# FFN input projections as seven block products in place of eight, with the first chunk's activations kept through DRAM

### What is the reference?

```python
D_MODEL, SEQ, DEC_BATCH, DEPTH, D_FF, CONV_WIDTH = 1024, 1024, 8, 2, 2816, 3

def causal_dwconv(x, prev, w):
    T = x.shape[1]
    xp = jnp.concatenate([prev.astype(x.dtype), x], axis=1)
    y = xp[:, 0:T] * w[0]
    for k in range(1, CONV_WIDTH):
        y = y + xp[:, k:k + T] * w[k]
    return y, xp[:, T:]

def conv_ffn(h, prev, w_in, conv_w, conv_b, w_out):
    a, v = jnp.split(h @ w_in, 2, axis=-1)
    a, buf = causal_dwconv(a, prev, conv_w)
    return (jax.nn.silu(a + conv_b) * v) @ w_out, buf

# in trunk, for each layer i, after its token mixer:
        h = rmsnorm(x, p['norm_ffn_pre'][i]) * (1 + sc2) + sh2
        o, buf = conv_ffn(h, ffn_prev[i], p['ffn_w_in'][i], p['ffn_conv_w'][i], p['ffn_conv_b'][i], p['ffn_w_out'][i])
        x = x + g2 * rmsnorm(o, p['norm_ffn_post'][i])
```

### Which lines change?

Feature tiles 0 and 1 of each layer are computed as before. For the other 20, tokens (516 + 516), K (512 + 512) and the pair of gate and value block form a 2 x 2 by 2 x 2 block product, computed with seven products of half size in Winograd's form of Strassen's scheme: `X1 X2 Y6 Y7 Y4 Z5 Z3`, each 4 K-tiles x 3 matmuls x 2 halves of 258 tokens. VectorE forms four sums of weight blocks per feature tile, ScalarE and VectorE split each of the seven weight operands, and four sums of activation blocks are formed and split once per layer. X, Y and Z accumulate in three pairs of PSUM banks; ScalarE and VectorE read them out between the products and add them into `p1_sb`, `a_sb` and `v2_sb`. The activation sums take the room of `act_hi` and `act_lo`, so chunk 0 of tiles 0 to 17 goes to DRAM too and is loaded and split again (groups of six tiles) when the last products have read the sums; tiles 18 to 21 are kept on the chip. `h_raw_rows` on ScalarE writes unsplit copies of the activations between the steps of the normalisation ahead of the FFN.

```diff
+HT = T // 2
+QT = HT // 2
+NPL = 2
+NF = KF - NPL
+KH = KD // 2
+OPS = ["Y6", "X2", "Z5", "Y7", "X1", "Y4", "Z3"]
+KEPT = 18
+PARTS_KEPT = [(0, 6), (6, 12), (12, 18)]
...
+        def fast_ps(op):
+            b = {"X": 0, "Y": 3, "Z": 6}[op[0]]
+            return ps[:, b:b + 2, 0:QT]
+
+        def halves(ap):
+            return ap.rearrange("p (z n) -> p z n", z=2)
+
+        def fast_raw(op, i):
+
+            a, v = fr[2 * (i % 2)], fr[2 * (i % 2) + 1]
+            return {"X1": a[:, 0:KH, :], "X2": a[:, KH:KD, :], "Z3": v[:, KH:KD, :], "Y6": op_raw["Y6"][:], "Y7": op_raw["Y7"][:],
+                    "Z5": t1_sb[:], "Y4": t4_sb[:]}[op]
+
+        def fast_h(op):
+
+            if op == "X1":
+                return h_hi[:, 0:KH, 0:HT], h_lo[:, 0:KH, 0:HT]
+            if op == "X2":
+                return h_hi[:, KH:KD, 0:HT], h_lo[:, KH:KD, 0:HT]
+            if op == "Y4":
+                return h_hi[:, KH:KD, HT:T], h_lo[:, KH:KD, HT:T]
+            if op == "Z3":
+                return h_hi[:, 0:KH, HT:T], h_lo[:, 0:KH, HT:T]
+            return s_hi[op][:], s_lo[op][:]
...
-            def store_g(stage, n):
+            def store_g(stage, n, kept):
                 for f in range(n):
+                    if stage != "sc" and f == KF - 1:
+                        d = 2 * (stage == "f1") + 1
+                        for u in range(2):
+                            pool.wait_ge(g_out[u], 8 * (UP0[stage] + KEPT))
+                        for i, op in enumerate(("Y6", "Z5", "Y7")):
+                            pool.wait_ge(pe_out, X_TURNS + d // 2 * NOP + fast_at(op, NF - 1) + 1)
+                            load_act(d, i)
                     pool.wait_ge(g_ready, UP0[stage] + f + 1)
-                    pool.dma_start(act_d[1:NU, :, f, :].rearrange("c p t -> p c t"),
-                                   g_sb[f % 2][:, UC:T].rearrange("p (c t) -> p c t", c=NU - 1)).then_inc(g_out[f % 2], 16)
+                    c0 = 0 if f < kept else 1
+                    pool.dma_start(act_d[c0:NU, :, f, :].rearrange("c p t -> p c t"),
+                                   g_sb[f % 2][:, c0 * UC:T].rearrange("p (c t) -> p c t", c=NU - c0)).then_inc(g_out[f % 2], 16)
...
+            def h_raw_rows(c, m, u, b):
+
+                k, bias, w = m % KH, b[:, m, 0:1], HT - UC
+                rest = r21 if m < KH else r22
+                if c == 0 and m < KH:
+                    act.activation(r11[:, k, 0:UC], u[:, m, :], ACT.Identity, bias=bias)
+                if c == 1:
+                    if m < KH:
+                        act.activation(r11[:, k, UC:HT], u[:, m, 0:w], ACT.Identity, bias=bias)
+                    act.activation(r21[:, k, 0:UC - w] if m < KH else r22a[:, k, :], u[:, m, w:UC], ACT.Identity, bias=bias)
+                if c == 2:
+                    act.activation(rest[:, k, UC - w:TP - HT], u[:, m, 0:PL], ACT.Identity, bias=bias)
+                    if k == 0:
+                        act.activation(rest[:, :, TP - HT:HT], u[:, m:m + KH, PL:UC], ACT.Copy)
...
+            def h_round(j, m, u, b, fast=False):
 
                 c = j % NU
                 act.wait_ge(u_ready, KD * j + m + 1)
                 if m == 0 and c == NU - 1:
                     act.activation(h_hi[:, :, TP:T], u[:, :, PL:UC], ACT.Copy)
                 n = UC if c < NU - 1 else PL
+                if fast and m:
+                    h_raw_rows(c, m - 1, u, b)
+                if fast and m == KD - 1:
+                    h_raw_rows(c, m, u, b)
                 act.activation(h_hi[:, m, c * UC:c * UC + n], u[:, m, 0:n], ACT.Identity, bias=b[:, m, 0:1]
                                ).then_inc(hh_ready, 1)
...
+                def op_split(op, i):
+                    if op in ("X1", "X2"):
+                        act.wait_ge(cols_in[2 * (i % 2)], MOD_COLS + 16 * (l * NF // 2 + i // 2 + 1))
+                    elif op == "Z3":
+                        act.wait_ge(cols_in[2 * (i % 2) + 1], MOD_COLS + 16 * (l * NF // 2 + i // 2 + 1))
+                    else:
+                        act.wait_ge(fs_ready, 4 * l * NF + fast_sum(op, i))
+                    if i:
+                        act.wait_ge(pe_out, X_TURNS + l * NOP + fast_at(op, i - 1) + 1)
+                    elif op in ("Z5", "Y4", "Z3"):
+                        act.wait_ge(w_done, blocks[n0 + 2 * NPL - 1].done)
+                    act.activation(op_hi[op][:], fast_raw(op, i), ACT.Copy).then_inc(act_out, 1)
+
+                def first_part(i):
+                    act.wait_ge(pe_out, X_TURNS + l * NOP + fast_at("X1", i) + 1)
+                    wait(act, dve_psum, MOD_PARTS + 5 * (l * NF + i - 1) + 4 if i else 0)
+                    act.activation(halves(p1_sb[:]), fast_ps("X1"), ACT.Copy).then_inc(act_psum, 1)
+
+                def first_half(i):
+                    act.wait_ge(pe_out, X_TURNS + l * NOP + fast_at("X2", i) + 1)
+                    act.wait_ge(conv_done, UP0[stage] + NPL + i)
+                    act.activation(halves(a_sb[:, 2:2 + HT]), fast_ps("X1"), ACT.Copy).then_inc(act_psum, 1)
...
+                for i in range(NF):
+                    more = i < NF - 1
+                    if more:
+                        op_split("X1", i + 1)
+                    first_part(i)
+                    op_split("Y4", i)
+                    op_split("Z3", i)
+                    if i:
+                        silu(NPL + i - 1)
+                    if NPL + i - 1 >= KEPT:
+                        gate_hi(stage, NPL + i - 1, kept_hi[3][:, NPL + i - 1 - KEPT, :])
+                    if more:
+                        op_split("Y6", i + 1)
+                    else:
+                        hi_to(b_down)
+                    first_half(i)
+                    if i == 0:
+                        sum_hi("Z3")
+                    if more:
+                        op_split("X2", i + 1)
+                        op_split("Z5", i + 1)
+                        op_split("Y7", i + 1)
+                hi_to(b_down + 1)
+                for n in range(3):
+                    act_hi_group(d, n)
+                hi_to(b_down + 2)
+                silu(KF - 1)
+                gate_hi(stage, KF - 1, kept_hi[3][:, KF - 1 - KEPT, :])
...
+                def op_low(op, i):
+                    dve.wait_ge(act_out, X_HALVES + taken + fast_ready(op, i))
+                    dve.tensor_tensor(op_lo[op][:], fast_raw(op, i), op_hi[op][:].bitcast(F32), ALU.subtract
+                                      ).then_inc(dve_out, 1)
+
+                def sums(i):
+                    a, v = fr[2 * (i % 2)], fr[2 * (i % 2) + 1]
+                    for u in range(2):
+                        dve.wait_ge(cols_in[2 * (i % 2) + u], MOD_COLS + 16 * (l * NF // 2 + i // 2 + 1))
+                    if i:
+                        dve.wait_ge(pe_out, X_TURNS + taken + fast_at("Y6", i - 1) + 1)
+                    dve.tensor_tensor(t1_sb[:], v[:, 0:KH, :], a[:, 0:KH, :], ALU.subtract).then_inc(fs_ready, 1)
+                    dve.wait_ge(fs_ready, summed + fast_sum("Z5", i))
+                    dve.tensor_tensor(op_raw["Y6"][:], v[:, KH:KD, :], t1_sb[:], ALU.subtract).then_inc(fs_ready, 1)
+                    dve.wait_ge(fs_ready, summed + fast_sum("Y6", i))
+                    dve.tensor_tensor(t4_sb[:], a[:, KH:KD, :], op_raw["Y6"][:], ALU.subtract).then_inc(fs_ready, 1)
+
+                def last_sum(i):
+                    v = fr[2 * (i % 2) + 1]
+                    if i:
+                        dve.wait_ge(pe_out, X_TURNS + taken + fast_at("Y7", i - 1) + 1)
+                    dve.tensor_tensor(op_raw["Y7"][:], v[:, KH:KD, :], v[:, 0:KH, :], ALU.subtract).then_inc(fs_ready, 1)
+
+                def second(i):
+                    dve.wait_ge(g_ready, UP0[stage] + NPL + i)
+                    dve.wait_ge(pe_out, X_TURNS + taken + fast_at("Y6", i) + 1)
+                    dve.wait_ge(act_psum, MOD_ROWS + 2 * (l * NF + i) + 1)
+                    dve.tensor_tensor(halves(v2_sb[:, 0:HT]), halves(p1_sb[:]), fast_ps("Y6"), ALU.add).then_inc(dve_psum, 1)
+
+                def third(i):
+                    dve.wait_ge(pe_out, X_TURNS + taken + fast_at("Y7", i) + 1)
+                    dve.tensor_tensor(halves(v2_sb[:, HT:T]), halves(p1_sb[:]), fast_ps("Y6"), ALU.add).then_inc(dve_psum, 1)
+                    dve.wait_ge(dve_psum, MOD_PARTS + at_v + 5 * i + 2)
+                    dve.tensor_tensor(halves(v2_sb[:, HT:T]), halves(v2_sb[:, HT:T]), fast_ps("Z5"), ALU.add).then_inc(dve_psum, 1)
+
+                def second_half(i):
+                    dve.wait_ge(pe_out, X_TURNS + taken + fast_at("Y4", i) + 1)
+                    dve.tensor_tensor(halves(a_sb[:, 2 + HT:2 + T]), halves(p1_sb[:]), fast_ps("Y6"), ALU.add).then_inc(dve_psum, 1)
+                    dve.wait_ge(dve_psum, MOD_PARTS + at_v + 5 * i + 4)
+                    dve.wait_ge(act_psum, MOD_ROWS + 2 * (l * NF + i) + 2)
+                    conv_f(NPL + i)
+
+                def last_part(i):
```

(194 more changed lines are left out.)

215 lines of the change are left out of this document (137 added, 78 removed).

### What does the profiler show before the change?

How to read it: one execution, slowest core, us unless ns; L and a number is a source line. 1 busy time by engine, 2 the same in 40 slices (tenths; PEclk the granted TensorE clock), 3 DMA queues, 4 the chain that set the end, 5 groups by cost and what they waited for, 6 DMA issues and landing times.

```text
span 2669.1 us, 41300 instructions
## 1 busy us (share of the span) xinstructions
PE 2558.2 (96%) x18190; PEld 2409.7 (90%) x18190; DVE 1229.4 (46%) x1834; ACT 813.2 (30%) x1283; POOL 135.5 (5%) x208
## 2 busy tenths in 40 slices
PE   7999999899999999999999998789899999999997
PEld 5888999899999999999975776679899999999996
DVE  5422247533333334665354445877633333334553
ACT  4210134322222224443334453044321222224432
POOL 1000000000000000000002000200000000000000
PEclk8999999999999999999999999899999999999998
DMA  9677232222211145654210033863222112235653
GB/s 338 218 265 257 74 115 97 83 64 64 64 61 58 60 132 184 207 166 126 68 32 20 23 140 144 329 235 104 77 64 62 57 60 63 64 125 177 193 180 107
DMA packets 323155, 330.78 MB, mean 124 GB/s; under 512 B 14605, under 2 KB 297586, under 8 KB 311133
## 3 DMA queue, kind: packets, MB, share of 16 engines
q1 hardware_dynamic: 301393, 205.48, 24.7%
q0 software_dynamic: 21584, 122.67, 12.2%
HBM read 282.85 MB, written 45.48 MB: 123 GB/s over the span
## 4 chain that ended last, share of the span: by engine, by line
PE 84%; DVE 8%; DMA 3%; ACT 2%; issue 2%; SPq 1%; POOL 0%; DVEq 0%; ACTq 0%; POOLq 0%
PE ps L2061 16%; PE ps L2063 16%; PE ps L2062 16%; PE ps L2113 7%; PE ps L2115 7%; PE ps L2114 7%; PE ps L1936 2%; PE ps L2382 2%; PE ps L2409 2%; PE ps L1946 1%; PE ps L2433 1%; PE ps L2336 1%; DVE o_sb L1459 1%; DVE ss_x L1385 1%; DVE xc L1464 1%
## 5 line engine op out<-in xcount | busy, mean ns | idle before, releaser
L2061 PE MATMUL ps<-h_hi,w_hi 128*128 128x344 f32 x2736 | 878.9, 321 | 3.7 <-ACT a_sb L1082 2.1
L2063 PE MATMUL ps<-h_hi,w_lo 128*128 128x344 f32 x2736 | 875.6, 320 | 0.0
L2062 PE MATMUL ps<-h_lo,w_hi 128*128 128x344 f32 x2736 | 875.5, 320 | 0.0
L2061 PEld LDWEIGHTS ps<-h_hi,w_hi 128*128 128x128 f32 x2736 | 516.4, 189 | 9.1 <-issue 4.3
L2063 PEld LDWEIGHTS ps<-h_hi,w_lo 128*128 128x128 f32 x2736 | 516.1, 189 | 0.0
L2062 PEld LDWEIGHTS ps<-h_lo,w_hi 128*128 128x128 f32 x2736 | 515.2, 188 | 0.0
L1306 DVE TENSOR_TENSOR w_lo<-w_raw,w_hi 128x1024 fp32r<-128x1024 f32 (+1 forms) x278 | 325.0, 1177 | 283.4 <-ACT w_hi L889 282.9
L889 ACT ACTIVATE w_hi<-w_raw 128x1024 fp32r<-128x1024 f32 (+1 forms) x278 | 281.5, 1019 | 382.8 <-DMA w_raw<-in_ffn_w_out 146.1
L2113 PE MATMUL ps<-act_hi,w_hi 128*128 128x344 f32 x832 | 266.7, 321 | 0.3 <-DVE w_lo L1306 0.3
L2115 PE MATMUL ps<-act_hi,w_lo 128*128 128x344 f32 x832 | 266.2, 320 | 0.0
L2114 PE MATMUL ps<-act_lo,w_hi 128*128 128x344 f32 x832 | 265.5, 319 | 0.0
(11 more groups left out here) (312 smaller groups left out, 2917.4 us busy)
## 6 DMA issues: line engine op xcount, KB each, us to landing
w_raw<-in_ffn_w_out SPq DMA_DIRECT2D x96, 512.0 KB, 3.5
w_raw<-in_ffn_w_in SPq DMA_DIRECT2D x88, 512.0 KB, 3.8
mod_late<-in_mod_w SPq DMA_DIRECT2D x40, 1024.0 KB, 9.7
w_raw<-in_ffn_w_out SPq DMA_DIRECT2D x48, 384.0 KB, 3.1
act_d<-g_sb POOLq DMA_DIRECT2D x52, 344.0 KB, 3.2
xc<-x_d POOLq DMA_DIRECT2D x12, 1376.0 KB, 6.6
x_d<-xc POOLq DMA_DIRECT2D x9, 1376.0 KB, 5.1
w_raw<-in_sc_w_in SPq DMA_DIRECT2D x24, 512.0 KB, 3.8
```

Of the source, the lines that this page charges most:

```text
L2061: pe.matmul(o, w_hi[k.slot][:, t, :], h_hi[:, t, up_cols(c)], start=t == 0, stop=False)
L2062: pe.matmul(o, w_hi[k.slot][:, t, :], h_lo[:, t, up_cols(c)], start=False, stop=False)
L2063: ins = pe.matmul(o, w_lo[k.slot][:, t, :], h_hi[:, t, up_cols(c)], start=False, stop=t == KD - 1)
```

### How fast was the old version?

| | kernel before |
| --- | --- |
| median of 3 runs | 2670.98 us |
| span of the profiled execution | 2669.1 us |
| PE busy | 2558.2 us (96%), 18190 matmuls |
| VectorE / ScalarE / GpSimd busy | 1229.4 / 813.2 / 135.5 us |
| DMA | 330.78 MB, mean 124 GB/s |
| mean granted TensorE clock | 0.984 of full speed |
| chain that ended last | PE 84%, VectorE 8%, DMA 3% |
| three matmul lines of the input projections in it (L2061, L2062, L2063) | 16% each |

### What did the forecast say?

The prediction took TensorE to set the time where the change acts. From 2671 us it took off 92 us for 40 tiles and added 16 us for the edges: 2595 us, range 2570 to 2635 us.

### Faster or slower?

The edit saved 2.4% of the run time.

The changed kernel took 2609.72 us (median of 4 runs, 2607.61 to 2613.69) against 2673.85 us for the kernel before (median of its 4 runs by then). The ratio is 0.9758, with a 95% interval of 0.9737 to 0.9779: 64 us faster. Predicted were 2595 us and a range of 2570 to 2635 us.

The account below looks back on a forecast made before the run.

Parts of the forecast that it names:

- The pace of a 258-column matmul: Input projections on TensorE: a 258-column matmul takes 0.121 us, so a changed feature tile costs 20.3 us, 2.3 us less.
- about 15 us a tile: VectorE's work in a changed feature tile: splits, sums, read-outs, convolution and product, about 15 us, within TensorE's 20.3 us.
- The rival: Steady tiles: VectorE and ScalarE, waiting on each other, need 24 us a tile; 2743 us; chance of slower by over 0.5%: 0.07.
- The edges: Around each layer's steady tiles: TensorE waits for sums, unsplit copies and chunk 0's reload, 8 us a layer, 16 us in all.
- the reload and split of chunk 0: Ahead of the down projection: its last group can start only behind the sums' last reading; part of 8 us a layer.
- the unsplit copies: Copies of the activations ahead of the FFN: they help leave TensorE waiting, part of the 8 us in each layer.
- the pace of the steady tiles: Input projections: 40 of the 44 feature tiles, bound by TensorE, each take 2.3 us less, saving 92 us.

### Why the time fell, and why by less than was predicted

The main cause of the gain: TensorE sets the time of the input projections, and with seven half-size products in place of eight a feature tile now needs 168 matmuls of 258 columns in place of 144 of 344. In the steady stage it is busy without a gap before and after, at 0.157 us and 0.1205 us a matmul, so a tile takes 20.25 us instead of 22.6. The two stages became 42.3 and 42.0 us shorter. The run in which one of the seven products was computed twice shows that the missing eighth product is the whole gain: each stage was 55 us longer again, and the kernel took 2725.96 us, 54.5 us more than before the change. With eight products the smaller cut, the sums and the detours only cost.

Point by point:

- The pace of a 258-column matmul was predicted at 0.121 us, from one 256-column fp32r matmul in the attention; it measured 0.1205 us. This step held. The Trainium skill (TensorE: Matmul & The Clock Gate, "Back-to-back issue gap") has N / 2.4 + 2.5 ns for an isolated matmul at full clock, by which 258 columns take an estimated 110 ns; these fp32r matmuls, each with a weight load of its own, measured 120.5 ns, and the measurement decides.
- VectorE was predicted at about 15 us a tile, within TensorE's 20.3 us; it measured 15.1 us, and TensorE did not wait for it in a steady tile. The rival, that VectorE and ScalarE would need 24 us a tile, fell. The 512-element sums and subtractions took 684 to 693 ns where 0.65 us had been put in. The Trainium skill (VectorE: DVE Perf Modes, "The TRN2 errata — SBUF-src ops pay a fixed extra latency per instruction") gives (N + 151) / 0.96 for such an fp32 operation, 691 ns at 512 elements; the trace agrees.
- The edges were put at 8 us a layer, 16 us in all. This is the term that was mis-sized. Ahead of the FFN the change lost 4.1 and 7.4 us, at the first output tile of the down projection 4.4 and 6.0 us, and inside each stage about 4.6 us: 46.8 us would have been the gain of 20 steady tiles, and 42.3 and 42.0 us came. That is some 31 us, about twice the term. Smaller differences elsewhere add up to 1 us in the kernel's favour.
- At the down projection the prediction named the reload and split of chunk 0, and that was right in the main. The third group of chunk 0 can only be loaded behind the last reading of the activation sums, and its split stands in VectorE's queue among the last tile's convolution and gate. With one feature tile in six loaded and split, the first output tile took 12.8 and 12.7 us, as before the change, instead of 17.1 and 18.7. But the wait for the group was only 1.02 and 2.55 us; further on TensorE waited another 2.79 and 1.28 us for VectorE's copies of the convolution's last tokens, which stand at the end of the same queue.
- Ahead of the FFN the unsplit copies were named, but only as a part of the 8 us. ScalarE interleaves them with the high-part copies, which took 3.89 us for eight without them and started 1.13 us apart with them; the evacuation of output tiles and the squares of the next norm stand behind in the same queue. With the copies left out layer 0's stretch was as long as before the change (123.2 against 123.3 us). In layer 1 that gave back only 1 to 2 of 7.4 us, but the execution traced without the copies began this stretch at half the clock; with the copies and eight products the stretch lost 5.0 us. In the changed kernel a weight block landed later there (ScalarE waited 6.03 us for it instead of 4.47), TensorE waited 2.09 us instead of 0.54, and 7 us at a granted clock of 0.51 followed, where before the change it was 1.00. That is about the size of the rest, but no run isolates it, and why the block landed later stays open.
- What the prediction left out: a wait can cost more than its length, as TensorE may run at the lower clock afterwards. Behind the wait of 2.55 us in layer 1's first output tile the mean granted clock was 0.73 for 6.3 us. Not every wait did this: behind the one of 2.79 us in layer 0 the clock stayed full over the next 7.7 us.

So the pace of the steady tiles was worth 93.5 us, of which 84 us came, and about 22 us were lost at the four entries.

### What carries over to other kernels?

Where TensorE is full, a block product of seven for eight pays nearly what the columns say (a tile had 0.875 of the columns and took 0.896 of the time), if the shorter matmul keeps its pace and the engines that form, split and add the blocks need clearly less than a tile's time (here 15.1 of 20.25 us). Budget the entries and exits separately: what the new operands displace (here most of a third of the activations) comes back exactly when the engines that must split it are busy with the last tile. Operations added to an engine that is busy only a third of the time (ScalarE, 36%) still delay everything behind them in its queue.

### What did the runs show of the hardware?

An fp32r matmul costs more than its columns. At full clock 344 columns took 156.9 ns and 258 took 120.5 ns, so 86 columns are 36.4 ns, 0.42 ns each, about a cycle of 2.4 GHz. At that price an estimated 11 to 13 ns of every matmul do not go with its columns. So the cut into more, shorter matmuls makes 192 of them 0.55 us dearer than 144 uncut ones, 11 us for 20 tiles; in the run with eight products the stage was 12.7 us longer than before the change.

The clock after a wait, in the changed kernel (windows of the trace: the length, the busy time and count of TensorE, its weight loads, VectorE, ScalarE and GpSimd, then the granted clock as a share of 2.4 GHz, the DMA share and GB/s):

```profile
479.70:482.50 2.80, 2.80 (x20) 2.80 (x19) 2.80 (x7) 0.00 (x0) 0.12 (x1) 1.00 0.00 0
488.50:491.50 3.00, 3.00 (x12) 3.00 (x11) 0.65 (x4) 0.10 (x1) 0.00 (x0) 0.50 0.00 0
```

Between the two lies a wait of TensorE of 3.82 us for the sums of squares and a short sum over tokens. The same 344-column matmuls then run at 1.2 GHz (0.50), 0.29 us apart in place of 0.157.
